# Routing from the query weights head by head, in a GLA, attention and PEER layer

## The chip, the cores and the metric

The kernel runs on one core of a Trainium2 chip. The metric is the device time of one execution in microseconds (us). Three executions of the kernel before took 3267.19 to 3274.29 us, with a median of 3273.51. One further execution was profiled; it took 3278.39 us, and its trace spans 3276.6 us.

## The reference

One layer on 1024 prompt rows and 32 sample rows (the sample has a cache of 1024 past rows), all in float32:

```
h = rmsnorm(x, g1);  z = h @ w_in                     # q, k, v, gates of two mixers
log_a = log_sigmoid(z_lr @ w_gla_a2 + b_gla_a) / 16   # gate logits of GLA (lowrank 16)
logf  = log_sigmoid(z_ff + b_fox_f)                   # forget gate of the attention
x = x + concat[GLA(z, log_a), attention(z, logf)] @ w_out
h = rmsnorm(x, g2)                                    # PEER:
q = (h @ w_q).reshape(rows, 8 heads, 2, 128)
s = einsum(q, subkeys)                                # 2 x 128 scores per head
16 experts of each head: top 16 of the sums of the top 16 of both halves
x = x + sum over the 128 experts e of a row: softmax_e * gelu(u_e . h) * v_e
```

The expert table has 16384 rows of u and v, 1024 floats each.

## The kernel before

Rows are worked in nine tiles: tiles 0 to 7 are 128 prompt rows each, tile 8 is the sample (its 32 rows four times over). `BATCHES = [[0], [1, 2], [3, 4], [5, 6], [7, 8]]` says which tiles share a pass over the weights.

Each engine runs one program made of two generators. The **front** works, batch by batch, through `mix_front` (projections with the 12 chunks of w_in, gates), `gla`, `attend`, `project` (4 chunks of w_out) and `route` (8 chunks, one for each PEER head). The **back** has 1056 slots. In each slot GpSimd (POOL L731) gathers for every row of a tile one expert's [u | v], 1 MB, into `uv_ring`, which has 8 slots; VectorE (DVE L1677) forms the dot products with u; ScalarE (ACT) makes gelu and a diagonal matrix of the coefficients; TensorE (PE L1315) adds the weighted v into `ps_acc`, or VectorE does it (L1691). A slot of the ring is free again when its sum is done. `drive` interleaves the two: first `PROLOGUE` steps of the front (all of batch 0 up to its first routed head), then in front of each slot as many steps as the table of `front_plan` says. So batch b+1 is mixed and routed while the experts of batch b are gathered.

The weights come as chunks of 1 MB into two buffers, `weight_chunk`. All loads are issued by SyncE (SP) in one order written by hand, and a chunk's load waits until PE has used the chunk two before it. With the first chunk of a batch come its rows twice: turned (`rows_T`) and as they are (`mix_rows`); both add to one semaphore, `x_in`.

The route does not multiply by w_q. In batch 0 the kernel folds w_q and the subkeys of a head into one 1024 x 256 matrix: SP loads w_q turned into `uv_ring` (L694) and the subkeys (L691), PE multiplies them (`fold_keys`, L1038, 32 calls placed between the steps of `gla` and `attend` of tile 0), ACT copies the results (`fold_out`, L761), and SP stores them to a scratch tensor in DRAM (L702), 16 times 512 KB. From there `chunk` reads a head's matrix, and a unit of the route (one tile, one head) is eight matrix products of rows_T with it (L1286). Behind a unit, ACT copies the 256 scores (L948), DVE picks the 16 experts and ACT writes their numbers to `expert_index` (L927), for which the gathers wait.

For the sample, `cache` (L665) loads the past keys and values over those of the prompt: K in one transfer of 2 MB when tile 7's scores are done, three small ones, and V in one of 2 MB when tile 7's last value is done. PE waits for all of them (`cache_in`) ahead of the first score of tile 8 (L1164).

Of the kernel before, what the change touches and what calls it, by code (L numbers as in the profile page):

```python
# [54 lines left out]
CW = 2 * DKEY  # L55
PAIRS = 6
# [18 lines left out]
FOLDS = 4 * PH  # L75
# [68 lines left out]

def route_steps(ts):
    return UNIT * (PH * len(ts) - 1) + UNIT_ENDS
# [71 lines left out]
def front_plan():  # L218
# [7 lines left out]
    for ts in BATCHES:  # L226
# [13 lines left out]
        for i, t in enumerate(ts):  # L240
            for j in range(PH):
                m = j * n + i
                due.append((base + UNIT * m + UNIT_ENDS, SLOTS * t + slots_of(t) // PH * j))
# [57 lines left out]
def stream(nc, ctx, io, dram):  # L301
# [20 lines left out]
    wa = sb("w_gate", [LR, GATES])  # L322
    ba = sb("b_gate", [P, GATES])
    bf = sb("b_forget", [P, FH])
# [14 lines left out]
    xT = [sb(f"rows_T{i}", [P, KD, P]) for i in range(NB)]  # L339
# [3 lines left out]
    zs = [sb(f"z_small{i}", [P, LR + FH]) for i in range(NB)]  # L343
# [10 lines left out]
    own = sb("mixing_or_attention", [P, 5440])  # L354
# [14 lines left out]
    lrT = [part(1056 + P * i, P)[0:LR] for i in range(NB)]  # L369
# [12 lines left out]
    s1 = [part(3648 + 256 * b, 2, NKEY) for b in range(2)]  # L382
    s2 = part(4160, 2, NKEY)
    cand = part(4416, TOPK, TOPK)
    cand2 = part(4672, TOPK, TOPK)
    hot = own[:, 4928:5440].rearrange("p (k c i) -> p k c i", k=TOPK, c=2)
# [43 lines left out]
    wb = [sb(f"weight_chunk{b}", [P, 2 * D]) for b in range(WBUF)]  # L430
# [4 lines left out]

    subkeys = sums[:].rearrange("p b d -> p (b d)")
    folded = [h2[:], diag[:].rearrange("p r q -> p (r q)")]
# [9 lines left out]
    la_ps = [Q_flat[i][:, 0:GATES] for i in range(NB)]  # L447
    bT_ps = [Q_flat[i][:, 0:GP * P].rearrange("p (i t) -> p i t", i=GP) for i in range(NB)]
    cT_ps = [Q_flat[i][0:NC_ROWS, 256:384] for i in range(NB)]
    lrT_ps = [Q_flat[i][0:LR, 384:512] for i in range(NB)]  # L450
# [8 lines left out]
    x_in = [sem(f"x_loaded{i}") for i in range(NB)]  # L459
    res_in = [sem(f"x_residual_loaded{i}") for i in range(NB)]  # L460
    wb_in = [sem(f"weight_chunk_loaded{b}") for b in range(WBUF)]
    init = sem("inited")

# [4 lines left out]
    zs_mm = sem("z_small_projected")  # L468
    zs_ev = sem("z_small_in_sbuf")
    z_mm = sem("z_projected")  # L470
    z_ev = sem("z_in_sbuf")
    lr_t = sem("lowrank_transposed")
    lr_ev = sem("lowrank_T_ready")
# [52 lines left out]
    sub_in = sem("subkeys_loaded")  # L526
    wq_in = [sem(f"peer_q_head_loaded{h}") for h in range(PH)]
    f_mm = sem("keys_folded")
    f_ev = sem("keys_folded_in_sbuf")
    f_st = [sem(f"keys_folded_landed{b}") for b in range(2)]  # L530

    cache_in = sem("cache_loaded")
# [61 lines left out]
    EARLY, LATE = 10, 6  # L594
# [3 lines left out]
    def _(sp):  # L598
        def chunk(bi, c):
# [11 lines left out]
            j = c - IN_CH - OUT_CH  # L611
            if c < IN_CH:
                src = dram["w_in_chunks"][c]
            elif j < 0:
                src = dram["w_out"][c - IN_CH]
            else:
                if bi == 0:
                    for half in range(2):
                        sp.wait_ge(f_st[half], 16 * (j + 1))
                src = dram["keys_w"][j]  # L620
            sp.dma_start(wb[b][:], src).then_inc(wb_in[b], 16)

        def turned_rows(bi, ts):
            if bi:
                sp.wait_ge(s_mm, units_before(bi))
            for i, t in enumerate(ts):
                sp.dma_start(xT[i][:].rearrange("p k t -> p (k t)"), dram["xT"][t]).then_inc(x_in[i], 16)

        def rows(bi, ts):
            if bi:  # L630
                sp.wait_ge(q_t, fills_before(ts[0]))
            for i, t in enumerate(ts):
                sp.dma_start(mix[i][:], dram["xr"][t]).then_inc(x_in[i], 16)
# [30 lines left out]
        def cache():  # L664

            sp.wait_ge(at_mm, FH * TILES)
            sp.dma_start(kT[:, :, 0:PAST], dram["kT_past"]).then_inc(cache_in, 16)
            sp.wait_ge(past_st, 16)
            for x in range(PARTS):
                sp.dma_start(negc[x * PART_ROWS:x * PART_ROWS + FH, 0:PAST].rearrange("h (n t) -> h n t", t=P),  # L670
                             dram["negc_past"][:, x, :].rearrange("(n h) t -> h n t", h=FH)).then_inc(cache_in, 16)
            sp.wait_ge(pv, prob_quad(TILES, 0, 0))
            sp.wait_ge(v_st, 16 * TILES)
            sp.dma_start(v[:, 0:PB, :], io["cache_fox_v"].rearrange("(n p) c -> p n c", p=P)).then_inc(cache_in, 16)

        for bi, ts in enumerate(BATCHES):
            if ts[0] == TILES:
                cache()
            if bi == 0:
# [3 lines left out]
                chunk(bi, 0)  # L683
            else:
                chunk(bi, 0)
                turned_rows(bi, ts)
            rows(bi, ts)
# [17 lines left out]
            if TILES in ts and ts[0] != TILES:  # L705
# [12 lines left out]
    def _(pool):  # L718
        pool.memset(own[:], 0.0).then_inc(init, 1)
# [1074 lines left out]
```

## Time and profile before

| | |
|---|---|
| median of 3 executions | 3273.51 us (3267.19 to 3274.29) |
| profiled execution | 3278.39 us, span of its trace 3276.6 us |
| busy share of the span | PE 81%, DVE 77%, ACT 45%, POOL 39% |
| moved by DMA | 1282 MB, of it 1107 MB gathers; mean 391 GB/s |
| granted clock of PE, mean | 0.914 |

Busy shares are means over the span. Up to 179.63 us no expert is gathered; from there on gathers, mixing and routing run side by side.

### The profile page before, as it was taken

Reading aid. Unit: us, or ns where it says so; the run is one execution under the profiler, and the core shown is the slowest. Engines: PE = TensorE matmul, PEld = TensorE weight load, DVE = VectorE, ACT = ScalarE, POOL = GpSimd, SP = SyncE. Lnnn points to the kernel's source line nnn. Section 1 sums busy time; section 2 is a strip of 40 time slices with the busy share of each in tenths; the row PEclk is TensorE's granted clock in tenths of the full one; section 3 lists DMA queues with packets and bytes.
Section 4 is the critical chain, followed back from the end, with each engine's and each line's share of the span. In section 5 each row is a group of like instructions: output and inputs, shape, how many; then the busy total and the mean of one; then the engine's idle time right before and its main releaser. Section 6 shows DMA issues by size and latency. Waiting matters only on the chain. (4 is left out here: it accounts for less than half of the span.)

```text
span 3276.6 us, 33939 instructions
## 1 busy us (share of the span) xinstructions
PE 2649.4 (81%) x9229; PEld 1570.0 (48%) x9229; DVE 2535.2 (77%) x5535; ACT 1482.7 (45%) x3915; POOL 1285.2 (39%) x1061
## 2 busy tenths in 40 slices
PE   6868778887886888887977898777987879877867
PEld 5746546443563455444643455444653435433422
DVE  1288797999658877998668787998668767888964
ACT  1444364444326663444235664444235644444432
POOL 0024332444434444433444444343444434444443
PEclk9988867999899999998998999998999989989989
DMA  8489988999999999999999999999999989999998
GB/s 324 173 343 394 397 335 314 408 416 413 389 421 415 385 414 412 414 422 398 422 421 384 386 421 421 412 416 374 418 421 394 406 335 404 421 421 417 399 421 354
DMA packets 188183, 1282.37 MB, mean 391 GB/s; under 512 B 24040, under 2 KB 25848, under 8 KB 36312
## 3 DMA queue, kind: packets, MB, share of 16 engines
q0 software_dynamic: 152064, 1107.36, 82.7%
q1 hardware_dynamic: 31160, 166.84, 12.7%
q10 hardware_dynamic: 4768, 6.00, 0.5%
q8 instruction: 73, 1.20, 0.1%
q14 instruction: 118, 0.97, 0.1%
HBM read 1262.74 MB, written 17.38 MB: 391 GB/s over the span
## 5 line engine op out<-in xcount | busy, mean ns | idle before, releaser
L731 POOL DMA_INDIRECT uv_ring<-in_peer_uv,expert_index x1056 | 1280.3, 1212 | 1968.7 <-PE ps_acc L1315 1482.2
L1315 PE MATMUL ps_acc<-uv_ring,coef_diag 128*128 128x512 f32 x2728 | 1430.1, 665 | 476.5 <-ACT coef_diag L1006 448.2
L1677 DVE CUSTOM_DVE_ANT_0 uv_ring<-uv_ring,h_rows 128x1024 f32<-128x1024 f32 x1056 | 1281.3, 1220 | 357.3 <-DMA uv_ring<-in_peer_uv,expert_index 349.9
L1315 PEld LDWEIGHTS ps_acc<-uv_ring,coef_diag 128*128 128x128 f32 x2728 | 543.7, 210 | 1164.1 <-ACT coef_diag L1006 621.0
L1001 ACT ACTIVATE gelu_u_dot_h<-u_dot_h 128x2 f32<-128x2 f32 x528 | 107.3, 203 | 1425.5 <-DVE u_dot_h L1677 1416.7
L1691 DVE SCALAR_TENSOR_TENSOR v_sums<-uv_ring,coefficients,v_sums 128x1024 f32<-128x1024 f32 x366 | 469.4, 1282 | 31.2 <-ACT coefficients L1008 31.2
L1097 PE MATMUL ps_scores<-weight_chunk,rows_T 128*128 128x256 f32 x1728 | 404.2, 390 | 21.3 <-DMA weight_chunk<-in_w_in_chunks 21.2
L1097 PEld LDWEIGHTS ps_scores<-weight_chunk,rows_T 128*128 128x128 f32 x1728 | 335.7, 196 | 100.5 <-issue 29.2
L1286 PE MATMUL ps_scores<-weight_chunk,rows_T 128*128 128x256 f32 x1152 | 262.8, 382 | 2.6 <-DMA weight_chunk<-scratch_keys_w 1.8
L1006 ACT ACTIVATE coef_diag<-coef_diag,gelu_u_dot_h 128x128 f32<-128x128 f32 x682 | 253.6, 397 | 16.6
L1286 PEld LDWEIGHTS ps_scores<-weight_chunk,rows_T 128*128 128x128 f32 x1152 | 220.7, 192 | 63.3 <-issue 34.2
L998 ACT ACTIVATE coef_diag<-ident,expert_weight 128x128 f32<-128x128 f32 x650 | 236.4, 388 | 0.3
L1001 ACT ACT_TABLE_LOAD x173 | 222.0, 1283 | 11.9 <-DVE u_dot_h L1677 8.9
L1164 PE MATMUL ps_scores<-k_pairs_T,mixing_or_attention 64*128 64x512 f32 (+4 forms) x240 | 119.9, 583 | 29.6 <-issue 17.8
L1526 DVE TENSOR_REDUCE neg_max<-ps_scores 128x1 f32<-128x128 f32 (+8 forms) x72 | 58.3, 811 | 103.6 <-PE ps_scores L1167 100.1
L1254 PE MATMUL ps_scores<-weight_chunk,rows_T 128*128 128x256 f32 x576 | 133.4, 389 | 5.2 <-DMA weight_chunk<-in_w_out_chunks 4.3
L1254 PEld LDWEIGHTS ps_scores<-weight_chunk,rows_T 128*128 128x128 f32 x576 | 112.0, 196 | 31.7 <-issue 8.5
L1181 PEld LDWEIGHTS ps_out<-v_rows,mixing_or_attention 128*128 128x128 f32 x720 | 99.3, 209 | 28.6 <-issue 21.3
L1181 PE MATMUL ps_out<-v_rows,mixing_or_attention 128*128 128x64 f32 x720 | 100.0, 289 | 4.9 <-ACT mixing_or_attention L884 4.7
L1008 ACT ACTIVATE coefficients<-gelu_u_dot_h,expert_weight 128x1 f32<-128x1 f32 x374 | 101.9, 280 | 1.2 <-ACT gelu_u_dot_h L1001 0.2
L961 ACT ACT_TABLE_LOAD x71 | 91.1, 1283 | 1.2
L1677 DVE DVE_READ_ACCUMULATOR2_ANT u_dot_h<- 128x1 f32 x1056 | 86.8, 82 | 0.0
(194 smaller groups left out, 2154.3 us busy)
## 6 DMA issues: line engine op xcount, KB each, us to landing
weight_chunk<-in_w_in_chunks SPq DMA_DIRECT2D x60, 1024.0 KB
weight_chunk<-scratch_keys_w SPq DMA_DIRECT2D x40, 1024.0 KB
weight_chunk<-in_w_out_chunks SPq DMA_DIRECT2D x20, 1024.0 KB
uv_ring<-in_peer_uv,expert_index POOLq DMA_INDIRECT x1056
uv_ring<-in_w_peer_q_T SPq DMA_DIRECT2D x8, 1024.0 KB, 9.4
rows_T<-in_x_T SPq DMA_DIRECT2D x9, 512.0 KB
mix_rows<-in_x_rows SPq DMA_DIRECT2D x9, 512.0 KB
x_mid<-in_x_rows SPq DMA_DIRECT2D x9, 512.0 KB
```

The costliest lines, as they stand in the source:

```text
L731: pool.indirect_dma_start(out=ring[:, s % RING, :], out_offset=None, in_=dram["uv"], in_offset=bass.IndirectOffsetOnAxis(ap=idx[:, t % IDX ...
L998: act.activation(diag[:, (GRP * g + n) % RING, :], matrix[:], ACT.Copy, scale=gw[:, t % IDX, i + n:i + n + 1]).then_inc(dgw, 1)
L1001: act.activation(gel[:, g % 2, :], dots[:, g % 2, :], ACT.Gelu).then_inc(geld, 1)
L1006: act.activation(diag[:, r, :], diag[:, r, :], ACT.Copy, scale=gel[:, g % 2, n:n + 1]).then_inc(dgd, 1)
L1097: mm = pe.matmul(S[:, lo:lo + CW], xT[i][:, k, :], wb[chunk % WBUF][:, k * CW:(k + 1) * CW], start=(k == 0), stop=(k == KD - 1), skip_grou ...
L1164: pe.matmul(S[:, lo + x:lo + y], fqT[a:a + FD, pair, :], kT[a:a + FD, pair, x:y], start=True, stop=False)
L1181: mm = pe.matmul(O[:, h, :], pT[k % 2][0:blocks[n], n - 4 * q, :], v[0:blocks[n], n, h * FD:(h + 1) * FD], start=(n == 0), stop=(n == len( ...
L1254: mm = pe.matmul(S[:, 512 * (step % 3):512 * (step % 3) + CW], xT[i][:, k, :], wb[chunk % WBUF][:, k * CW:(k + 1) * CW], start=(k == 0), s ...
L1286: mm = pe.matmul(S[:, 512 * (m % 3):512 * (m % 3) + CW], xT[i][:, k, :], wb[chunk % WBUF][:, k * CW:(k + 1) * CW], start=(k == 0), stop=(k ...
L1315: mm = pe.matmul(acc[:, c, :], diag[:, r, :], ring[:, r, D + c * 512:D + (c + 1) * 512], start=first, stop=False, skip_group_check=True)
L1677: dve.tensor_tensor_reduce(out=ring[:, s % RING, 0:D], in0=ring[:, s % RING, 0:D], in1=h2[:], scale=1.0, scalar=0.0, op0=ALU.mult, op1=ALU ...
L1691: dve.scalar_tensor_tensor(out=sums[:, b, :], in0=ring[:, (GRP * g + x) % RING, D:], scalar=coef[:, g % 2, x:x + 1], in1=so_far, op0=ALU.m ...
```

## The change

The fold goes, with its loads, its stores and its scratch tensor. The chunk of a head now holds the head's columns of w_q and its subkeys, 128 x 2304 floats instead of 128 x 2048. The route of a head has two stages. First PE multiplies with the w_q columns as the stationary operand and the rows of all tiles of the batch as the moving one, once for each half of the key; ACT copies the query (`pq_ps` to `pqT`). Then each unit is two products of a query half with the subkeys. The numbers of steps of the route go from 154 to 145 for a batch of one tile (in `PROLOGUE` from 131 to 140) and from 273 to 290 for two.

Three more edits come with it. The small projection is made turned, with its weights stationary, so that the transposition of the lowrank part, one copy and one addition for each tile go. `x_in` is split in two, so that DVE's L1375 waits for the turned rows alone; the plain rows of the next batch are requested behind the sixth of the eight chunks of the route, and the turned ones when the last query is done. The sample's K comes in four transfers, each when two heads of tile 7 have scored, V in two halves, each when four heads of tile 7 have their values; PE waits for the K of a head ahead of its scores and for its half of V ahead of its value.

```diff
-SCORES_AT, CHAIN_AT, KEYS_AT, EXP_AT = 10, 14, 21, 25
-NUMBER_AT, INVERSE_AT, WEIGH_AT = 29, 29, 32
+SCORES_AT, CHAIN_AT, KEYS_AT, EXP_AT = 6, 10, 17, 21
+NUMBER_AT, INVERSE_AT, WEIGH_AT = 25, 25, 28
+def query_at(ts, c):
+    return UNIT // 2 * c * len(ts) // 2
+def turn_at(ts):
+    return query_at(ts, 1) + UNIT // 2 * len(ts) // 2 + 2
+def unit_at(ts):
+    return turn_at(ts) + 3
...
     @block.sync
...
             else:
-                if bi == 0:
-                    for half in range(2):
-                        sp.wait_ge(f_st[half], 16 * (j + 1))
-                src = dram["keys_w"][j]
-            sp.dma_start(wb[b][:], src).then_inc(wb_in[b], 16)
+                sp.dma_start(wb[b][:], dram["w_q"][c - IN_CH - OUT_CH]).then_inc(wb_in[b], 16)
         def turned_rows(bi, ts):
             if bi:
-                sp.wait_ge(s_mm, units_before(bi))
+                sp.wait_ge(pq_mm, 2 * PH * bi)
...
         def cache():
-            sp.wait_ge(at_mm, FH * TILES)
-            sp.dma_start(kT[:, :, 0:PAST], dram["kT_past"]).then_inc(cache_in, 16)
+            for x in range(FH // 2):
+                sp.wait_ge(at_mm, FH * (TILES - 1) + 2 * (x + 1))
+                sp.dma_start(kT[:, x, 0:PAST], dram["kT_past"][:, x, :]).then_inc(cache_k[x], 16)
...
-            sp.wait_ge(pv, prob_quad(TILES, 0, 0))
             sp.wait_ge(v_st, 16 * TILES)
-            sp.dma_start(v[:, 0:PB, :], io["cache_fox_v"].rearrange("(n p) c -> p n c", p=P)).then_inc(cache_in, 16)
+            for x in range(2):
+                half = slice(FH // 2 * FD * x, FH // 2 * FD * (x + 1))
+                sp.wait_ge(pv, prob_quad(TILES - 1, FH // 2 * (x + 1) - 1, quads(TILES - 1) - 1) + 1)
+                sp.dma_start(v[:, 0:PB, half], io["cache_fox_v"][:, half].rearrange("(n p) c -> p n c", p=P)).then_inc(cache_v[x], 16)
...
             for c in range(1, IN_CH):
                 chunk(bi, c)
-                if bi == 0 and c == 3:
-                    sp.dma_start(subkeys, dram["subkeys_T"].rearrange("p a k -> p (a k)")).then_inc(sub_in, 16)
-                if bi == 0 and c >= IN_CH - PH:
-                    h = c - (IN_CH - PH)
-                    sp.dma_start(ring[:, h, :], dram["w_qT"][h]).then_inc(wq_in[h], 16)
...
-                for x in range(2 * PH):
-                    sp.wait_ge(f_ev, 2 * (x + 1))
-                    sp.dma_start(dram["keys_w"][x // 2][:, x % 2 * D:(x % 2 + 1) * D], folded[x % 2]).then_inc(f_st[x % 2], 16)
...
             for c in range(IN_CH + OUT_CH + WBUF, CHUNKS):
                 chunk(bi, c)
+                if c == CHUNKS - 3 and bi + 1 < len(BATCHES):
+                    rows(bi + 1, BATCHES[bi + 1])
...
     @block.scalar
...
         def route(bi, ts):
...
+                j, r = divmod(step - turn_at(ts), UNIT * len(ts))
+                if r == 0 and 0 <= j < PH:
+                    q = PH * bi + j
+                    act.wait_ge(pq_mm, 2 * (q + 1))
+                    if j >= 2:
+                        act.wait_ge(s_mm, base + (j - 1) * len(ts))
+                    act.activation(pqT[q % 2][:, :, 0:len(ts) * P], pq_ps[q % 2][:, :, 0:len(ts) * P], ACT.Copy).then_inc(pq_ev, 1)
...
     @block.tensor
...
         def route(bi, ts):
...
-                    for k in range(KD):
-                        mm = pe.matmul(S[:, 512 * (m % 3):512 * (m % 3) + CW], xT[i][:, k, :], wb[chunk % WBUF][:, k * CW:(k + 1) * CW],
-                                       start=(k == 0), stop=(k == KD - 1))
+                for c in range(2):
+                    j, r = divmod(step - query_at(ts, c), UNIT * n)
+                    if r == 0 and 0 <= j < PH:
...
+                        if c == 0:
+                            pe.wait_ge(wb_in[chunk % WBUF], 16 * (chunk // WBUF + 1))
...
+                                pe.wait_ge(pq_ev, q - 1)
+                        for k in range(KD):
+                            mm = pe.matmul(pq_ps[q % 2][:, c, 0:n * P], wb[chunk % WBUF][:, k * CW + c * DKEY:k * CW + (c + 1) * DKEY],
+                                           xT_all[:, k, 0:n, :], start=(k == 0), stop=(k == KD - 1), skip_group_check=True)
+                        mm.then_inc(pq_mm, 1)
...
+                    pe.wait_ge(pq_ev, q + 1)
...
+                    for c in range(2):
+                        lo = 512 * (m % 3) + c * NKEY
+                        mm = pe.matmul(S[:, lo:lo + NKEY], pqT[q % 2][:, c, i * P:(i + 1) * P],
+                                       wb[chunk % WBUF][:, KD * CW + c * NKEY:KD * CW + (c + 1) * NKEY], start=True, stop=True, skip_group_check=True)
```

The order of instructions shows the change at three places. SP's queue in the projections of batch 0, of before (the pair L621, L694 comes eight times in a row, and behind the w_out chunks follow the sixteen stores L702):

```order
L621 DMA weight_chunk<-in_w_in_chunks 128x2048 x3
L691 DMA v_sums<-in_subkeys_T 128x2048
L621 DMA weight_chunk<-in_w_in_chunks 128x2048
L694 DMA uv_ring<-in_w_peer_q_T 128x2048
L621 DMA weight_chunk<-in_w_in_chunks 128x2048
L694 DMA uv_ring<-in_w_peer_q_T 128x2048
```

and of the changed kernel, from the first chunk to the two of w_out:

```order
L624 DMA weight_chunk<-in_w_in_chunks 128x2048
L640 DMA mix_rows<-in_x_rows 128x1024
L624 DMA weight_chunk<-in_w_in_chunks 128x2048 x11
L626 DMA weight_chunk<-in_w_out_chunks 128x2048 x2
L702 DMA scratch_negc_past<-past_neg_c_parts 64x384
```

Between the chunks of w_in nothing stands any more. PE in the attention of tile 0, of before (scores of a head L1164 to L1167, a turned probability block L1174, the value L1181, the fold L1038):

```order
L1038 MATMUL ps_acc<-v_sums,uv_ring 128x128 x16
L1164 MATMUL ps_scores<-k_pairs_T,mixing_or_attention 128x128
L1165 MATMUL ps_scores<-neg_c_parts_rows,head_of_parts 128x128
L1167 MATMUL ps_scores<-causal_neg,ident_b 128x128
L1038 MATMUL ps_acc<-v_sums,uv_ring 128x128 x12
```

and of the changed kernel, the first two heads:

```order
L1137 MATMUL ps_scores<-k_pairs_T,mixing_or_attention 128x128
L1138 MATMUL ps_scores<-neg_c_parts_rows,head_of_parts 128x128
L1140 MATMUL ps_scores<-causal_neg,ident_b 128x128
L1137 MATMUL ps_scores<-k_pairs_T,mixing_or_attention 128x128
L1138 MATMUL ps_scores<-neg_c_parts_rows,head_of_parts 128x128
```

The products of the fold between two heads are gone. PE in the route of batch 0, of before, from the last step of the projection (four units, the first sums, and so on):

```order
L1265 MATMUL ps_turn<-ident,mix_rows 128x128 x8
L1286 MATMUL ps_scores<-weight_chunk,rows_T 128x256 x32
L1315 MATMUL ps_acc<-uv_ring,coef_diag 128x512 x4
L1286 MATMUL ps_scores<-weight_chunk,rows_T 128x256 x8
L1315 MATMUL ps_acc<-uv_ring,coef_diag 128x512 x6
```

and of the changed kernel (a query L1259, a unit's scores L1274, sums L1301):

```order
L1239 MATMUL ps_turn<-ident,mix_rows 128x128 x8
L1259 MATMUL ps_turn<-rows_T,weight_chunk 128x128 x16
L1274 MATMUL ps_scores<-weight_chunk,mixing_or_attention 128x128 x2
L1259 MATMUL ps_turn<-rows_T,weight_chunk 128x128 x16
L1274 MATMUL ps_scores<-weight_chunk,mixing_or_attention 128x128 x2
L1259 MATMUL ps_turn<-rows_T,weight_chunk 128x128 x16
```

A unit that was eight products of 256 columns is now sixteen of 128 and two behind a copy of ACT's.

## Rows read from the trace of the kernel before

**Rows 1.** Windows by stage: length, busy time (count), granted clock, DMA share, GB/s.

```profile
core 0: us, PE busy (x) PEld busy (x) DVE busy (x) ACT busy (x) POOL busy (x), PEclk, DMA share, GB/s
0.00:16.50 16.50, 3.31 (x16) 3.35 (x16) 3.31 (x9) 0.00 (x0) 4.84 (x5) 1.00 0.80 258
16.50:79.53 63.03, 50.45 (x209) 40.52 (x208) 8.38 (x37) 12.43 (x19) 0.00 (x0) 0.97 0.88 343
79.53:129.72 50.19, 46.55 (x389) 42.33 (x389) 17.04 (x47) 29.91 (x63) 0.00 (x0) 0.97 0.46 181
129.72:136.57 6.85, 4.68 (x27) 3.40 (x25) 1.77 (x5) 4.25 (x18) 0.00 (x0) 0.84 0.66 230
136.57:165.21 28.64, 20.87 (x80) 16.90 (x81) 3.13 (x6) 5.11 (x8) 0.00 (x0) 0.80 0.42 147
165.21:179.63 14.42, 12.56 (x50) 10.53 (x51) 8.22 (x34) 3.27 (x10) 0.00 (x1) 0.89 0.42 147
179.63:3276.60 3096.97, 2511.00 (x8464) 1453.02 (x8462) 2493.32 (x5398) 1427.73 (x3799) 1280.34 (x1056) 0.91 0.98 400
```

**Rows 2.** Window inside the routing of batch 2, same columns.

```profile
1250.00:1460.00 210.00, 170.58 (x478) 92.39 (x477) 196.10 (x541) 99.60 (x297) 87.13 (x74) 0.93 1.01 415
```

**Rows 3.** Timeline of DVE, the first rows: start, length, what, [idle before, releaser].

```profile
11.81 1.22 DVE L1375 TENSOR_TENSOR rows_T<-rows_T,g_norm 128x1024 f32<-128x1024 f32 x1 [8.79 <-DMA mix_rows<-in_x_rows]
```

**Rows 4.** Timeline of PE, the fifth and the last chunk of w_in.

```profile
36.32 3.72 PE L1097 MATMUL ps_scores<-weight_chunk,rows_T 128*128 128x256 f32 x16 [0.75 <-DMA weight_chunk<-in_w_in_chunks]
...
75.04 3.72 PE L1097 MATMUL ps_scores<-weight_chunk,rows_T 128*128 128x256 f32 x16 [1.21 <-DMA weight_chunk<-in_w_in_chunks]
```

**Rows 5.** The page's list of DMA issues: count, KB each, us to landing.

```profile
uv_ring<-in_w_peer_q_T SPq DMA_DIRECT2D x8, 1024.0 KB, 9.4
```

**Rows 6.** Timelines of SP and PE, the third and fourth chunk of w_out.

```profile
145.61 3.78 SPq L621 DMA_DIRECT2D weight_chunk<-in_w_out_chunks  x2
150.49 7.17 PE L1254 MATMUL ps_scores<-weight_chunk,rows_T 128*128 128x256 f32 x32 [1.47 <-DMA weight_chunk<-in_w_out_chunks]
```

**Rows 7.** Window of line L1038 alone, GLA and attention of tile 0.

```profile
79.53:136.57 57.04, 34.44 (x256) 31.58 (x256) 0.95 0.49 187
```

**Rows 8.** Line L761 by itself: duration ns min/median/max, first and last start.

```profile
L761 ACT ACTIVATE h_rows<-ps_acc x16: 572/597/628, 81.7 to 126.4; 128x512 f32<-128x512 f32 x16
```

**Rows 9.** Timeline of PE, the fold between two levels of the GLA.

```profile
93.96 1.16 PE L1038 MATMUL ps_acc<-v_sums,uv_ring 128*128 128x128 f32 x8
...
95.64 1.16 PE L1038 MATMUL ps_acc<-v_sums,uv_ring 128*128 128x128 f32 x8
```

**Rows 10.** Timelines of PE and DVE, attention of tile 0, heads 0 and 6 and the end.

```profile
104.35 3.93 PE L1038 MATMUL ps_acc<-v_sums,uv_ring 128*128 128x128 f32 x32
108.22 0.48 PE L1164 MATMUL ps_scores<-k_pairs_T,mixing_or_attention 64*128 64x128 f32 x2
...
131.74 0.48 PE L1164 MATMUL ps_scores<-k_pairs_T,mixing_or_attention 64*128 64x128 f32 x2
...
135.83 0.69 DVE L1532 TENSOR_TENSOR mix_rows<-ps_out,row_sums_inv 128x512 f32<-128x512 f32 x1 [1.41 <-PE ps_out L1181]
```

**Rows 11.** Timelines of ACT and POOL, the first unit's scores and the first gather.

```profile
170.55 0.38 ACT L948 ACTIVATE mixing_or_attention<-ps_scores 128x256 f32<-128x256 f32 x1 [5.41 <-PE ps_scores L1286]
179.63 1.08 POOL L731 DMA_INDIRECT uv_ring<-in_peer_uv,expert_index  x1 [174.25 <-ACT expert_index L927]
```

**Rows 12.** Line L1286 in batches 0 and 2: duration ns min/median/max, first and last start.

```profile
L1286 PE MATMUL ps_scores<-weight_chunk,rows_T x128: 379/379/767, 165.2 to 242.0; 128*128 128x256 f32 x128
...
L1286 PE MATMUL ps_scores<-weight_chunk,rows_T x224: 379/379/635, 1265.7 to 1469.7; 128*128 128x256 f32 x112
```

**Rows 13.** Timelines of SP and PE and a window, ahead of the sample's attention.

```profile
2608.05 0.42 SPq L674 DMA_DIRECT2D v_rows<-in_cache_fox_v  x1
2644.39 2.04 PE L1164 MATMUL ps_scores<-k_pairs_T,mixing_or_attention 64*128 64x512 f32 x2 [17.83 <-issue]
2640.00:2660.00 20.00, 15.61 (x38) 6.28 (x39) 8.45 (x11) 4.46 (x9) 4.71 (x4) 0.67 0.29 108
```

More of the change, by code:

```diff
@@ L55 @@
 CW = 2 * DKEY
+QW = KD * CW + 2 * NKEY
 PAIRS = 6
@@ L338, in stream @@
     xr = [sb(f"x_mid{i}", [P, D]) for i in range(NB)]
-    xT = [sb(f"rows_T{i}", [P, KD, P]) for i in range(NB)]
+    xT_all = sb("rows_T", [P, KD, NB, P])
+    xT = [xT_all[:, :, i, :] for i in range(NB)]
     mix = [sb(f"mix_rows{i}", [P, D]) for i in range(NB)]
@@ L368, in stream @@
     gl = [part(264 * (2 + i), GATES + FH) for i in range(NB)]
-    lrT = [part(1056 + P * i, P)[0:LR] for i in range(NB)]
+    zsT = [part(1056 + P * i, P)[0:LR + FH] for i in range(NB)]
     AT = part(1792, GH, P)
@@ L381, in stream @@
     fqT = part(3136, FH // 2, P)
[L382 to L386, printed above, removed]
+    s1 = [part(3136 + 256 * b, 2, NKEY) for b in range(2)]
+    s2 = part(3648, 2, NKEY)
+    cand = part(3904, TOPK, TOPK)
+    cand2 = part(4160, TOPK, TOPK)
+    hot = own[:, 4416:4928].rearrange("p (k c i) -> p k c i", k=TOPK, c=2)
+    pqT = [part(2112 + 2 * NB * P * b, 2, NB * P) for b in range(2)]
     qe = [sb(f"q_exp_b{a}", [P, GP, P]) for a in range(2)]
@@ L429, in stream @@
     coef = sb("coefficients", [P, 2, GRP])
-    wb = [sb(f"weight_chunk{b}", [P, 2 * D]) for b in range(WBUF)]
+    wb = [sb(f"weight_chunk{b}", [P, QW]) for b in range(WBUF)]
     ring = sb("uv_ring", [P, RING, 2 * D])
@@ L458, in stream @@
     late_in = sem("late_consts_loaded")
-    x_in = [sem(f"x_loaded{i}") for i in range(NB)]
+    xT_in = [sem(f"x_T_loaded{i}") for i in range(NB)]
+    xr_in = [sem(f"x_rows_loaded{i}") for i in range(NB)]
     res_in = [sem(f"x_residual_loaded{i}") for i in range(NB)]
@@ L524, in stream @@
     s_st = sem("gla_states_landed")
[L526 to L532, printed above, removed]
+    pq_mm = sem("peer_queries_done")
+    pq_ev = sem("peer_queries_T_ready")
+    cache_k = [sem(f"cache_keys_loaded{x}") for x in range(FH // 2)]
+    cache_c = sem("cache_neg_c_loaded")
+    cache_v = [sem(f"cache_values_loaded{x}") for x in range(2)]
     q_t = sem("quads_turned")
@@ L683, in _ @@
                 chunk(bi, 0)
+                rows(bi, ts)
             else:
@@ L1025, in _ @@
         pe.wait_ge(g1_in, 32)
-        def fold_keys(x):
-            if x >= FOLDS:
-                return
-            h, quarter = divmod(x, 4)
-            pe.wait_ge(wq_in[h], 16)
-            if x == 0:
-                pe.wait_ge(sub_in, 16)
-            wait(pe, f_ev, x - 1)
-            for y in range(4):
-                k, c = 2 * quarter + y // 2, y % 2
-                mm = pe.matmul(acc[:, x % 2, y * NKEY:(y + 1) * NKEY], ring[:, h, c * D + k * P:c * D + (k + 1) * P],
-                               subkeys[:, (2 * h + c) * NKEY:(2 * h + c + 1) * NKEY], start=True, stop=True)
-            mm.then_inc(f_mm, 1)
         def past():
@@ L1059, in mix_front @@
                         for k in range(KD):
[L1060 removed]
+                            mm = pe.matmul(zsT_ps[i], w_small[:, k, :], xT[i][:, k, :], start=(k == 0), stop=(k == KD - 1), skip_group_check=True)
                         mm.then_inc(zs_mm, 1)
[L1062 removed]
+                if step == n + 4:
                     if bi == 0:
@@ L1067, in mix_front @@
                         pe.wait_ge(zs_ev, t + 1)
-                        pe.transpose(lrT_ps[i], zs[i][:, 0:LR], ident[:]).then_inc(lr_t, 1)
-                if step == n + 5:
-                    for i, t in enumerate(ts):
-                        pe.wait_ge(lr_ev, t + 1)
-                        pe.matmul(la_ps[i], lrT[i], wa[:], start=True, stop=True).then_inc(la_mm, 1)
-                if step == n + 9:
+                        pe.matmul(la_ps[i], zsT[i], wa[:], start=True, stop=True).then_inc(la_mm, 1)
+                if step == n + 8:
                     for i, t in enumerate(ts):
```

143 lines of the change are left out of this document (59 added, 84 removed).

## Prediction

> **What bounds the kernel now.** I read the windows by stage first. From 179.63 us to the end the DMA engines are 0.98 busy and move 400 GB/s [rows 1]; inside a stage of routing their share is 1.01 at 415 GB/s, while DVE is busy 196.10 of 210 us and PE 170.58 [rows 2]. The gathers' bytes therefore set the pace of 3097 us, with DVE close behind. The reader is to see two places that they do not set: the 179.63 us ahead of the first gather, with DMA shares from 0.42 to 0.88 [rows 1], and a hole ahead of the sample's attention, where the share is 0.29 for 20 us [rows 13]. A change pays if it shortens the first, fills the second, or takes bytes from the rest; it costs if it adds bytes to the rest, or holds an engine back longer than the ring of eight slots (20 us at 2.5 us a gather, 1.05 MB at 415 GB/s) covers.
>
> **Ahead of the first gather: start and projections.** DVE's first row weighing waits for the plain rows until 11.81 us [rows 3]. It needs only the turned ones, which are requested first. The next bound is chunk 0; I take it at 12.2 us, where the 1.22 us of L1375 and 3.3 us of PE [rows 1, 3] behind data at some 7.5 us would also end, instead of 16.5: 4.3 us (bounds 0 and 4.6, all that stands between 11.81 and 16.5).
>
> The chunks of w_in then come at (75.04 - 36.32) / 7 = 5.5 us, of which PE works 3.72, and each waits for DMA [rows 4]: a chunk shares the engines with a transfer of turned w_q, which lands after 9.4 us [rows 5]. Alone, a chunk lands 4.9 us after its issue, as the third of w_out shows (145.61 to 150.49) [rows 6]. With two buffers a chunk then comes every (4.9 + 3.72) / 2 = 4.3 us, and twelve take 51.7 us: the projections end at about 64.2 instead of 78.8 us, **14.6 us** earlier with the start. The bounds are 8 us (no gain at the start, 4.8 us a chunk) and 16 us.
>
> **GLA and attention of tile 0.** Here the fold fills PE: 34.44 of 57.04 us [rows 7]. Between two levels of the GLA it takes 1.16 of 1.68 us, and the rows follow without a gap [rows 9], so PE paces them: seven levels less about 1.07 us net, 7.5 us. Ahead of head 0's scores PE folds for 3.93 us; I take 2 of them, since copies of the turned heads must end there too. Heads 0 to 5 with folds take from 108.22 to 131.74, 23.5 us; heads 6 and 7 and the tail without take 4.1 us [rows 10]. I give a head without fold 1.8 us (head 6 and 7 are quicker, but begin with their turns in the pipe), so 6 of them 11 us: 12.5 us less. Together **22 us**. Bounds: if PE's other work, DVE's and ACT's (less 32 copies of 0.597 us [rows 8]) stood wholly in series, 16.8 + 18.8 + 15.1 = 50.7 us would remain of 57.04 [rows 1, 7], a gain of 6; if the fold is all on the path, 34.
>
> The projection, 28.6 us at a clock of 0.80 [rows 1], has no fold in it and stays.
>
> **The first head.** Its scores were ready at 170.55, 5.3 us after the stage began; the first gather came 9.1 us later [rows 1, 11]. Now PE has 32 products of 128 columns instead of 16 of 256. The fold's rows are such products: 32 in 3.93 us [rows 10], against 3.72 for the 16 [rows 4], so about the same, at a cold clock double. Then a copy of ACT (0.38 us for 256 columns [rows 11]) with two hand-overs, and four products of 128 columns, 0.5 us warm and 1 cold. I add **2.5 us**, bounds 1.5 and 6.
>
> The first gather moves by -14.6 - 22 + 2.5 = **-34 us**, to about 145 (bounds -20 and -42). All of it counts, since behind it the gathers run into the DMA bound.
>
> **Bytes beside the gathers.** A chunk of the route grows by 128 x 256 x 4 = 131,072 bytes. Two of the 40 come ahead of the gathers; 38 x 131,072 = 4.98 MB at 415 GB/s [rows 2] are **+12 us**; I take 11, as some fall into holes. Bounds 0 and 12. The loads and stores of the fold, all ahead of the first gather, give nothing back here.
>
> **The sample's cache.** V is issued at 2608.05 and the first score of tile 8 starts at 2644.39, after 17.83 us of idle PE; the gathers run dry behind it, and 20 us at a share of 0.29 lose 14.2 us of DMA [rows 13]. "Issue" is no releaser; the only wait of that instruction on loads is `cache_in`, and V is the last of them. After the change the scores need K and the small transfers only, three of the four K pairs and the first V half come earlier, and the second V half (1 MB) has the time of four heads. I take **-13 us**, bounds 0 (the small transfers or K are the late ones) and -18.
>
> The Trainium skill speaks against splitting: "DMA: Bandwidth & Descriptors", section Bandwidth, wants at least 1 MiB in a transfer and gives each about 2 us of fixed cost. By that page four more transfers would be an estimated 8 us more; no row prices small loads beside gathers, and the sum goes without it.
>
> **Costed at nothing.** The turned small projection saves some 1.5 us of ACT and DVE for each tile, which lie in mixing beside the gathers. The plain rows requested early: no chunk waits for them, and they are the same bytes. The 40 query copies (about 0.6 us each, as a copy of 512 columns [rows 8]) go to ACT, 99.60 of 210 us busy [rows 2]. On PE a unit gains about 0.5 us by its score products, 36 us over 72 units, where PE idles 39 of 210 us [rows 2]: in batch 2 14 units of 16 products took 1265.7 to 1469.7 us, 15.4 us each [rows 12], so 2.9 us a unit. If this cover were gone, it would cost up to those 36 us.
>
> The new wait on PE is for `pq_ev`, ACT's copy, at the first unit of every head; behind it stand the sums L1315, for which POOL waits. It is placed three steps behind the copy's. The other is the chunk: its buffer is free when the scores of head j-2 are done, and it is wanted at the query of head j, in batch 0 19 steps later instead of 32. There eight units took 165.2 to 242.0 us [rows 12], 0.65 us a step, so 12.4 us, against a landing of 9.4 x 1.125 = 10.6 us beside other loads [rows 5]: barely in time; batches of two tiles have 27 steps of 15.4 / 16 us, 26 us.
>
> **Sum.** 3278.4 - 34 + 11 - 13 = 3242 for the profiled execution, which stood 4.9 us above the median of the runs: **3237 us**. Its own range is 3225 to 3249.
>
> **Rivals.**
> - *Half the prologue.* DVE's and ACT's chains pace the attention once the fold is gone: -17 instead of -34, 3254 us. For it: ACT and DVE have 34 us of work there [rows 1]; against: PE follows itself without gaps [rows 9, 10]. 0.12; a third of this with the next rival as well, 3267 us, within 0.2% of before.
> - *The hole stays*, because K or the small transfers are late, or V's halves of 1 KB rows land slowly: 3250 us. 0.09.
> - *The bytes cost nothing*, since DVE at 0.93 [rows 2] and not DMA limits the slots: 3226 us. 0.10.
> - *A colder PE.* Where the fold ends the granted clock falls from 0.97 to 0.84, and to 0.80 in the projection [rows 1]: nearer to the 1.2 GHz level the more PE waits. The 16.8 us of other work in GLA and attention would take up to as much again; with half of it on the path +8, 3245 us. 0.07. The Trainium skill has this as a rule ("TensorE: Matmul & The Clock Gate", section HAM oscillation): bursts that wait for data start cold each time.
> - *Slower.* PE's stop for the query copy or the chunk, once a head, holds the sums behind it. A unit has 2.9 - 0.5 = 2.4 us of idle PE left [rows 2, 12], 4.8 a head of two units. Each microsecond beyond that is paid 40 times, and 36 us are to be lost: from stops of 5.7 us a head on the kernel is slower. At 6.8 us it is 3237 + 80 = 3317 us. For it: the chunk in batch 0 is barely in time; against: that is eight heads, the ring covers 20 us, and batches of two tiles have slack. 0.07.
>
> **How the numbers follow.** The forecast has 0.55. A measurement of this kernel can tell some 0.2%, 6.5 us. Faster is all but the slower rival (0.07) and the third of the first rival (0.04): 0.89. For 8 in 10 the range leaves out the slower rival and the worst of the first: 3213 (bytes free and a prologue of -42) to 3261.
>
> **What would show it.** First gather near 145 us; chunks of w_in at 4.3 us; attention of tile 0 in about 15 us; no DMA share below 0.9 over 20 us ahead of the sample's attention; DMA bytes in the gather phase 5 MB more, at a share as before. Wrong it would be if L1259 waited for its chunk, or POOL for the sums, longer than before in the windows of routing.

## The result and the profile after

Six runs of the changed kernel took 3256.04 to 3261.15 us, median 3259.71; six of the kernel before, 3267.19 to 3274.29, median 3272.81. The ratio is 0.995, 95% interval 0.9936 to 0.9963: 13 us faster by the medians, 12 to 21 by the interval. The forecast was 36 us faster (3237): right in sign, wrong in size. The time lies outside the forecast's own range (3225 to 3249) and at the upper end of the wide one (3213 to 3261). (One correction to the text on the change: its step numbers for a batch of one tile stand the wrong way round, the route grows from 145 to 154 steps.)

The profiled execution took 3259.53 us with a span of 3257.7, 18.9 less than before. Its windows by stage answer to [rows 1], same columns:

```profile
0.00:13.04 13.04, 3.51 (x16) 2.45 (x17) 3.31 (x9) 0.00 (x0) 4.82 (x6) 1.00 0.81 266
13.04:69.53 56.49, 48.20 (x207) 38.64 (x207) 8.29 (x36) 12.05 (x18) 0.00 (x0) 0.97 0.66 231
69.53:104.42 34.89, 26.09 (x159) 21.32 (x159) 18.48 (x52) 17.14 (x48) 0.00 (x0) 0.63 0.19 63
104.42:133.25 28.83, 21.11 (x81) 17.04 (x81) 3.13 (x6) 5.11 (x8) 0.00 (x0) 0.80 0.43 155
133.25:148.98 15.73, 14.26 (x104) 13.49 (x104) 8.22 (x34) 4.02 (x13) 0.00 (x1) 0.89 0.41 149
148.98:3257.70 3108.72, 2560.41 (x8832) 1494.30 (x8832) 2487.39 (x5386) 1450.95 (x3837) 1285.75 (x1056) 0.91 0.98 400
```

The first five lines end 30.7 us earlier than in [rows 1]: the projections end 10.0 us earlier, GLA and attention of tile 0 take 34.9 instead of 57.0 us, the project stage is the same, the first head takes 1.3 us more. The last line is the surprise. From the first gather to the end it takes 3108.7 us where it took 3097.0, so of 30.7 us won 11.7 are lost again. About as much was forecast for the new bytes, but a hole of 14 us should have been filled there.

Three timelines of the changed kernel, as in [rows 3, 4, 11] (of PE the third, the fifth and the last chunk of w_in):

```profile
8.16 1.23 DVE L1361 TENSOR_TENSOR rows_T<-rows_T,g_norm 128x1024 f32<-128x1024 f32 x1 [5.13 <-DMA w_in_small<-in_w_in_small]
...
24.33 5.22 PE L1072 MATMUL ps_scores<-weight_chunk,rows_T 128*128 128x256 f32 x16 [3.78 <-DMA weight_chunk<-in_w_in_chunks]
...
34.41 3.72 PE L1072 MATMUL ps_scores<-weight_chunk,rows_T 128*128 128x256 f32 x16 [0.57 <-DMA weight_chunk<-in_w_in_chunks]
...
65.03 3.72 PE L1072 MATMUL ps_scores<-weight_chunk,rows_T 128*128 128x256 f32 x16 [1.08 <-DMA weight_chunk<-in_w_in_chunks]
...
148.98 1.08 POOL L734 DMA_INDIRECT uv_ring<-in_peer_uv,expert_index  x1 [143.62 <-ACT expert_index L915]
```

To see where the gather phase loses, I cut both traces at the slots where the front changes stage, and took from the length of each window the time of its bytes at 415.5 GB/s, about the rate of [rows 2]. What is left is DMA time without bytes. Worked out so from windows (us; the last line is bytes of the whole phase):

```
attention of    before  changed  old table  batch 3 moved  table+1  new cache only  before, new table
tiles 1, 2       12.7    12.5      12.8        12.7         24.1        12.9            12.7
tiles 3, 4        2.5     1.6       2.5         4.0          3.7         2.8             1.3
tiles 5, 6        5.0    20.3       1.7         4.6          3.7         3.3            16.2
tiles 7, 8       20.5    12.3       3.2         8.7         10.0         3.7            29.1
all stages      101.6   100.3      70.3        78.6         99.8        80.1           117.7
MB             1236.1  1241.5    1241.9      1241.3       1241.9      1236.8          1236.9
```

The two columns on the left say it: bytes cost what was forecast, 5.4 MB or 13 us; the sample's hole (tiles 7, 8) shrinks by 8 us only; and the attention of tiles 5 and 6, which the change does not touch, loses 15. The other stages win some 7 together. The other columns are experiments below: the changed kernel with the table of before, with batch 3 alone moved back, and with the table of before one slot late; the kernel before with the new cache loads, and with the new table. Each column is one trace, of an execution that stood up to 8 us off the median of its kernel, so single figures tell little; the loss in tiles 5 and 6 does, since it comes back in every trace of a kernel with the new table (16 to 20 us in six traces) and in none of the eight with another one (1 to 5 us).

What happens there is seen on PE. Windows over the attention of tiles 5 and 6, of the kernel before and of the changed one:

```profile
1777.15:1937.94 160.79, 140.99 (x576) 75.74 (x575) 124.81 (x178) 110.32 (x232) 74.64 (x62) 0.96 1.00 402
```

```profile
1742.64:1914.04 171.40, 150.22 (x564) 77.96 (x562) 124.73 (x177) 107.47 (x223) 74.13 (x59) 0.87 0.93 367
```

PE is busy 9 us longer with no more instructions; DVE and ACT do the same work; the granted clock is 0.87 instead of 0.96. PE's timeline of the changed kernel, at some places in that window:

```profile
1743.33 1.99 PE L1301 MATMUL ps_acc<-uv_ring,coef_diag 128*128 128x512 f32 x4
1749.29 6.30 PE L1301 MATMUL ps_acc<-uv_ring,coef_diag 128*128 128x512 f32 x8 [3.97 <-ACT coef_diag L1000]
1755.43 1.05 PE L1126 MATMUL ps_out<-z_gla_v,mixing_or_attention 128*128 128x128 f32 x8
...
1762.51 3.78 PE L1301 MATMUL ps_acc<-uv_ring,coef_diag 128*128 128x512 f32 x4 [3.43 <-ACT coef_diag L1000]
...
1782.18 3.50 PE L1301 MATMUL ps_acc<-uv_ring,coef_diag 128*128 128x512 f32 x4 [0.90 <-ACT coef_diag L1000]
...
1806.56 1.98 PE L1301 MATMUL ps_acc<-uv_ring,coef_diag 128*128 128x512 f32 x4 [0.96 <-ACT coef_diag L1000]
...
1824.02 2.07 PE L1137 MATMUL ps_scores<-k_pairs_T,mixing_or_attention 64*128 64x512 f32 x2 [2.91 <-ACT mixing_or_attention L862]
...
1829.29 3.62 PE L1301 MATMUL ps_acc<-uv_ring,coef_diag 128*128 128x512 f32 x4
```

The same four products take 1.99 us ahead of a pause and 3.62 to 3.78 behind one of 2.9 to 3.4 us: PE is at the lower of its two clock levels, 1.2 instead of 2.4 GHz, just where it has to catch up. A long pause is not the only way there: at 1782.18 they take 3.50 us behind a wait of 0.90, and at 1806.56 only 1.98 behind one of 0.96. Behind the pause at 1824 POOL waits 10.33 us for a sum, and the DMA engines run dry; its timeline and a window:

```profile
1833.17 1.35 POOL L734 DMA_INDIRECT uv_ring<-in_peer_uv,expert_index  x1 [10.33 <-PE ps_acc L1301]
1828.00:1834.00 6.00, 6.00 (x23) 3.92 (x22) 4.81 (x7) 4.81 (x9) 0.83 (x1) 0.58 0.05 19
```

The pauses come from a ring of three engines, each of which takes its work in the order of its program. It is followed here for the second one, from 1759 to 1762.51: PE, late by its slow sums, gives the output of the GLA at 1755.43; ACT waits for it; DVE waits for ACT's next step, with the dot products of a gathered expert behind it; ACT waits for these; and PE waits 3.43 us for the coefficients that ACT makes of them. DVE's timeline ahead of the second pause:

```profile
1759.30 0.18 DVE L1494 RECIPROCAL o_rstd<-o_std 128x4 f32<-128x4 f32 x1 [4.35 <-ACT o_std L833]
...
1760.56 1.22 DVE L1662 CUSTOM_DVE_ANT_0 uv_ring<-uv_ring,h_rows 128x1024 f32<-128x1024 f32 x1
```

ACT, at the same time, waits for PE's output of the GLA and then for these dots:

```profile
1756.52 0.28 ACT L831 ACTIVATE mixing_or_attention<-ps_out 128x128 f32<-128x128 f32 x1 [3.06 <-PE ps_out L1126]
...
1761.82 0.20 ACT L995 ACTIVATE gelu_u_dot_h<-u_dot_h 128x2 f32<-128x2 f32 x1 [0.95 <-DVE u_dot_h L1662]
```

So in each engine a step of the front stands ahead of work of the back, and other engines wait for that work. Which step stands ahead of which slot is what the table of `front_plan` decides. The longer route shifts it: the attention of tiles 5 and 6 stood at slots 528 to 589, and stands at 525 to 584; that of 7 and 8 moves from 783 to 780.

### The profile page after: what moved, and what is told of

Same layout as the page of the kernel before. It is cut to its first block and busy times, and to the rows that moved or that the text cites. A ratio compares the mean times of both kernels' runs of the same rounds, so it can differ in the third digit from the quotient of the medians.

```text
span 3257.7 us, 34318 instructions
## 1 busy us (share of the span) xinstructions
PE 2673.6 (82%) x9396; PEld 1587.3 (49%) x9396; DVE 2528.8 (78%) x5522; ACT 1489.3 (46%) x3922; POOL 1290.6 (40%) x1062
## 5 line engine op out<-in xcount | busy, mean ns | idle before, releaser
L1301 PE MATMUL ps_acc<-uv_ring,coef_diag 128*128 128x512 f32 x2744 | 1455.7, 672 | 451.1 <-ACT coef_diag L1000 430.5
L1301 PEld LDWEIGHTS ps_acc<-uv_ring,coef_diag 128*128 128x128 f32 x2744 | 552.1, 212 | 1113.3 <-ACT coef_diag L1000 569.5
L1072 PE MATMUL ps_scores<-weight_chunk,rows_T 128*128 128x256 f32 x1728 | 395.3, 384 | 18.8 <-DMA weight_chunk<-in_w_in_chunks 18.7
L1072 PEld LDWEIGHTS ps_scores<-weight_chunk,rows_T 128*128 128x128 f32 x1728 | 329.1, 192 | 98.9 <-issue 32.7
L1259 PE MATMUL ps_turn<-rows_T,weight_chunk 128*128 128x256 f32 (+1 forms) x1280 | 265.6, 362 | 2.7 <-ACT rows_T L902 2.6
L1259 PEld LDWEIGHTS ps_turn<-rows_T,weight_chunk 128*128 128x128 f32 x1280 | 226.8, 194 | 54.5 <-issue 30.8
L1228 PE MATMUL ps_scores<-weight_chunk,rows_T 128*128 128x256 f32 x576 | 133.8, 391 | 4.6 <-DMA weight_chunk<-in_w_out_chunks 3.9
L1228 PEld LDWEIGHTS ps_scores<-weight_chunk,rows_T 128*128 128x128 f32 x576 | 113.0, 197 | 30.8 <-issue 8.8
```

The lines of the kernel that those rows point to most:

```text
L1072: mm = pe.matmul(S[:, lo:lo + CW], xT[i][:, k, :], wb[chunk % WBUF][:, k * CW:(k + 1) * CW], start=(k == 0), stop=(k == KD - 1), skip_grou ...
L1228: mm = pe.matmul(S[:, 512 * (step % 3):512 * (step % 3) + CW], xT[i][:, k, :], wb[chunk % WBUF][:, k * CW:(k + 1) * CW], start=(k == 0), s ...
L1259: mm = pe.matmul(pq_ps[q % 2][:, c, 0:n * P], wb[chunk % WBUF][:, k * CW + c * DKEY:k * CW + (c + 1) * DKEY], xT_all[:, k, 0:n, :], start= ...
L1301: mm = pe.matmul(acc[:, c, :], diag[:, r, :], ring[:, r, D + c * 512:D + (c + 1) * 512], start=first, stop=False, skip_group_check=True)
```

## The experiments

All ratios are to the kernel before on the same chip; its medians there were 3276.0 to 3276.3 us, so that 0.995, the changed kernel's ratio, is 3260.

**The layout of the turned rows.** The query needs both tiles' columns side by side, so `rows_T` is one tile of [row block, tile, column] and a load writes pieces of 512 bytes. The page lists 10,944 more packets under 2 KB than before. My first theory was that these cost the missing DMA time. First the changed kernel with pieces of 4 KB:

```diff
+                for x in range(2):
+                    half = slice(KD // 2 * x, KD // 2 * (x + 1))
+                    sp.dma_start(xT_all[:, half].rearrange("p k i t -> p (k i t)"), dram["xT2"][bi - 1][:, D * x:D * (x + 1)]).then_inc(xT_in[x], 16)
```

> The changed kernel, with the turned rows of a two-tile batch loaded in pieces of 4 KB (half the row blocks of both tiles in each of two transfers) instead of 512 bytes; DVE waits for both. Nothing else differs. If the small pieces take the DMA time that the bytes do not explain (23.5 us more DMA busy time in the gather phase for 5 MB, of which 12 are the bytes'), this is 5 to 12 us faster than the changed kernel: 3248 to 3255 us. If the missing gain is a matter of where waits fall, it stays at 3260 within 3.

Measured: 3259.30 us, ratio 0.9955 (0.9939 to 0.9972). The same as the changed kernel; the theory falls. Then the layout alone, in the kernel before:

```diff
-    xT = [sb(f"rows_T{i}", [P, KD, P]) for i in range(NB)]
+    xT_all = sb("rows_T", [P, KD, NB, P])
+    xT = [xT_all[:, :, i, :] for i in range(NB)]
```

> The kernel before, with only the layout of the turned rows of the changed kernel (both tiles interleaved, so that a load writes 512-byte pieces). If the pieces cost DMA time: 5 to 12 us slower than before, 3278 to 3285 us. Otherwise 3273 within 3.

Measured: 3324.27 us, ratio 1.0147 (1.0121 to 1.0172), 48 us slower: far more than DMA time explains, and nothing in the changed kernel. SP's and DVE's timelines at the entry of batch 2 show why, first of this experiment, then of the changed kernel:

```profile
804.02 1.27 SPq L628 DMA_DIRECT2D rows_T<-in_x_T  x2
846.79 2.47 DVE L1376 TENSOR_TENSOR rows_T<-rows_T,g_norm 128x1024 f32<-128x1024 f32 x2 [19.50 <-DMA mix_rows<-in_x_rows]
```

```profile
747.63 1.26 SPq L634 DMA_DIRECT2D rows_T<-in_x_T  x2
801.73 2.36 DVE L1361 TENSOR_TENSOR rows_T<-rows_T,g_norm 128x1024 f32<-128x1024 f32 x2
```

With the old request DVE stands 19.5 us in front of the rows, and the dots behind it. (`x_in` counts turned and plain rows; the plain ones, queued behind, came last.) [rows 3] is the only place where the kernel before waits so. In the changed kernel the turned rows are requested 54 us ahead and DVE does not wait. So I put the request alone back to where it was, `sp.wait_ge(s_mm, units_before(bi))` for `sp.wait_ge(pq_mm, 2 * PH * bi)`:

> The changed kernel, with the turned rows of the next batch requested as before, when the last unit has its scores, instead of when the last query is done. In the kernel before, 512-byte pieces made these rows arrive after DVE wanted them (19.5 us of waiting at one batch's entry, 48 us in all). If the earlier request is what hides this in the changed kernel: 30 to 50 us slower than the changed kernel, 3290 to 3310 us. If they arrive in time anyway: 3260 within 4.

Measured: 3292.47 us, ratio 1.0043 (1.0028 to 1.0059), 33 us slower than the changed kernel (30 by the ratios). Its DVE waits 48.9 us in all for the turned rows. The earlier request is what pays for the layout.

**Bytes.** The changed kernel with `dram["w_q"]` of 2048 columns and `wb[...][:, c * NKEY:(c + 1) * NKEY]` in place of the subkeys:

> The changed kernel without its subkeys: a chunk of the route is 128 x 2048 floats again, and 256 columns of w_q stand in for the subkeys, so the choice of experts is another one. It takes the 5 MB out of the gather phase and nothing else. If the phase is bound by DMA time: 12 us faster than the changed kernel, 3248 us. If DVE or PE set the pace of the slots: 3260 within 3.

Measured: 3249.66 us, ratio 0.9922 (0.9901 to 0.9942). 10 us: DMA time binds, and the term of +11 stands, though loosely, since this interval just overlaps that of the changed kernel (0.9936 to 0.9963).

**The sample's cache.** The kernel before with the new `cache` and its waits, and the changed kernel with the old ones:

> The kernel before, with only the new loads of the sample's cache (four K transfers, two V halves, waits by head). If the hole of 14 us ahead of the sample's attention is filled for good: 13 us faster than before, 3260 us. If the time is given back behind it (in the changed kernel the lead of 14 us at slot 832 has shrunk to 5 at slot 848): 5 us faster or less, 3268 to 3273.

> The changed kernel with the sample's cache loaded as before (K in one transfer, V in one, all awaited ahead of the first score). If the new loads are worth what they brought to the kernel before (16 us): 16 us slower than the changed kernel, 3276 us. If part of it is given back in the changed kernel (its lead shrinks from 16 to 9 us behind the hole): 5 to 10 us slower, 3265 to 3270.

Measured: 3259.69 us, ratio 0.9953 (0.9935 to 0.9972), 16 us faster than before; and 3279.77 us, ratio 1.0008 (0.9993 to 1.0023), 20 us slower than the changed kernel. The cache alone brings as much as the whole change. So all the rest of it, with some 30 us won ahead of the first gather, nets nothing.

**The table.** The plan was worked out with the other kernel's step counts, and each front step mapped to its like; the route, longer or shorter, is stretched over the same slots. Of the edit to the changed kernel:

```diff
-        steps(route_steps(ts), ROUTE_STEP, ROUTING)
+        steps(plan_steps(ts), ROUTE_STEP, ROUTING)
...
-                due.append((base + unit_at(ts) + UNIT * m + UNIT_ENDS, SLOTS * t + slots_of(t) // PH * j))
+                due.append((base + UNIT * m + 33, SLOTS * t + slots_of(t) // PH * j))
...
+    return first, [max(first, at(f)) for f in upto], at(len(weight)), beside
```

> The changed kernel, with the table that says how many steps of the front stand ahead of each slot taken from the kernel before: every step of mixing stands at the slot where it stood before, the longer routes are stretched into the same slots, and VectorE has its 374 sums again. If the missing gain went where the table moved the attention of tiles 5 to 8 by 3 to 5 slots (15 us of DMA idle more in tiles 5 and 6, some 8 in tiles 7 and 8), this is 15 to 23 us faster than the changed kernel: 3237 to 3245 us, and the attention of tiles 5 and 6 takes about 166 us instead of 173.5. If the attention is slower for a cause inside it (its buffers, the clock), it stays at 3260 within 4.

> The kernel before, with the changed kernel's table: its mixing stands 3 to 5 slots earlier. If the place of the steps costs the time: 10 to 20 us slower than before, 3283 to 3293 us on this measure (3273 before), with the loss in the attention of tiles 5 and 6. Otherwise 3273 within 4.

Measured: 3241.74 us, ratio 0.989 (0.9869 to 0.9912), and 3300.72 us, ratio 1.0082 (1.0058 to 1.0106). The table alone is worth 18 us in the changed kernel and 25 in the kernel before, more than expected there. The attention of tiles 5 and 6 in the window of its slots, first of the changed kernel with the old table, then of the kernel before with the new one:

```profile
1753.80:1910.50 156.70, 136.81 (x576) 73.17 (x575) 124.87 (x178) 110.09 (x232) 75.83 (x62) 0.99 1.01 411
1772.32:1941.49 169.17, 146.71 (x564) 76.62 (x562) 124.63 (x177) 108.31 (x227) 72.84 (x60) 0.89 0.95 377
```

With the old table PE works 13.4 us less than in the changed kernel, for no fewer products, at a clock of 0.99. Its waits for ACT add up to nearly as much (19 us here, 21 there), but the longest is 2.4 us instead of 4.0. PE's longest groups of waits in these two windows (total, times, longest), of the old table and of the changed kernel:

```profile
PE ps_acc L1323 <- ACT coef_diag L1022: 13.5, 13, 2.4
```

```profile
PE ps_acc L1301 <- ACT coef_diag L1000: 14.3, 8, 4.0
```

To see whether this is local, the changed kernel kept its own table except for 96 slots of batch 3, which take their steps (`THEN`) from the old one:

```diff
+for s, f in enumerate(THEN, 510):
+    UPTO[s] = max(UPTO[s - 1], f)
```

> The changed kernel with its own table, except that batch 3, from the GLA of tile 6 to its projection, takes the slots it had before (attention of tiles 5 and 6 at slots 528 to 589 instead of 525 to 584). If the loss is local, made in that attention by where its steps fall between the slots, the 15 us of DMA idle in it go and all else stays: 3243 to 3249 us. If the old table wins by its sum over all stages, or by the 4 more sums on VectorE, 3256 or more.

Measured: 3239.14 us, ratio 0.989 (0.9876 to 0.9904). Moving that attention by 3 to 5 slots, with the GLA of tile 6 ahead of it and the projection behind it, brings the whole difference, more than expected; the 374 or 370 sums of VectorE do not matter (370 here). One pause of 3.1 us is still there, and the clock of that stage is 0.92, but only 4.6 us of DMA time are lost: a single pause need not cost much.

Then the old table one and two slots late, `[upto[max(0, s - 1)] for s in range(NS)]`, and with 2:

> The changed kernel with the table of the kernel before, every step one slot later. The sums and the gelu come once in two slots, so one slot turns odd and even places around. If the place against this pair of slots matters, pauses of PE of 3 to 4 us come back at some attention, and with them stretches at half the clock: 8 to 25 us slower than with the table itself (3242), 3250 to 3267 us. If the old table is better for another reason (later steps, less pressed), 3242 within 4.

> The same, every step two slots later, so that odd and even places stay as they were. If the place within the pair of slots is all that matters: 3242 within 4, as with the table itself. If any move of the steps against the stream of gathers can bring the pauses back: slower by 8 or more.

Measured: 3263.22 us, ratio 0.9954 (0.9939 to 0.9968), and 3244.12 us, ratio 0.9903 (0.9889 to 0.9917). One slot costs 21 us, two nothing that can be told, as the pair of slots would have it. But the loss is elsewhere: tiles 5 and 6 stay at 3.7 us, and the attention of tiles 1 and 2 goes from 12.8 to 24.1. A window of that stage, of the table one slot late:

```profile
450.00:480.00 30.00, 23.02 (x79) 14.90 (x78) 22.71 (x33) 17.28 (x38) 9.46 (x8) 0.50 0.70 256
```

The granted clock is 0.50, the lower level, throughout. An odd slot is thus not bad for every attention; which places are good for which tile I can only find by trying.

Last, the old table with the 4 KB pieces:

> The changed kernel with the table of the kernel before, and the turned rows loaded in pieces of 4 KB. The pieces alone brought nothing measurable to the changed kernel. If DMA time is what is left, the 8,192 fewer small pieces bring a few us: 3236 to 3241. If they are hidden, 3242 within 4.

Measured: 3240.58 us, ratio 0.9886 (0.9871 to 0.9901): no difference that can be told from the old table alone. This and the two versions at 0.989 beat both kernels, by 1.1% and 0.6%.

## Why the prediction was wrong

- **Ahead of the first gather** (-34 forecast, -30.7 in this trace): right, a little large. The trace is a favourable one: the ten traces with the new code there have the first gather at 149.0 to 156.0 us, the four with the old code at 179.6 to 180.8, on average 28 us apart. The chunks of w_in come every 4.4 us from 34.41 to 65.03, as worked out (4.3); but the start runs into a wait of 3.8 us for the third chunk that I had not listed, and the projections end at 69.5, not 64.2 (the terms given there, 12.2 and 51.7, add up to 63.9). GLA and attention of tile 0 took 22.1 us less, for a term of 22, but this agreement is luck. Up to the first score the gain is 5.8 us (7.5 and 2 forecast), behind it 16.4 (12.5 forecast). The windows, split at the first score, of before and of the changed kernel:

```profile
79.53:108.22 28.69, 27.17 (x247) 24.84 (x247) 15.58 (x42) 19.59 (x40) 0.00 (x0) 1.00 0.46 175
108.22:136.57 28.35, 24.06 (x169) 20.89 (x168) 3.23 (x10) 14.57 (x41) 0.00 (x0) 0.90 0.51 198
```

```profile
69.53:92.43 22.90, 15.00 (x102) 12.84 (x102) 14.90 (x41) 10.71 (x24) 0.00 (x0) 0.63 0.28 95
92.43:104.42 11.99, 11.09 (x57) 8.49 (x57) 3.58 (x12) 6.43 (x25) 0.00 (x0) 0.64 0.01 1
```

  The rival of the colder PE came true in its mechanism: the clock is 0.63 and 0.64 here. In the attention PE is busy 11.09 of 11.99 us, so it paced that part at the lower clock; what this cost is not shown. The Trainium skill has a rule ("TensorE: Matmul & The Clock Gate", section HAM oscillation) that bursts behind a wait for data start cold. The rows show it here behind a wait for ACT, first before, then in the changed kernel, the same eight products:

```profile
82.88 0.72 PE L1125 MATMUL ps_scores<-mixing_or_attention 64*128 64x128 f32 x8 [0.89 <-ACT mixing_or_attention L824]
```

```profile
72.38 1.23 PE L1100 MATMUL ps_scores<-mixing_or_attention 64*128 64x128 f32 x8 [2.19 <-ACT mixing_or_attention L814]
```

  The first head cost 1.3 us, not 2.5.
- **Bytes** (+11): right, 10 us by the runs, with a wide interval.
- **Cache** (-13): right in the mechanism, somewhat small: 16 us in the kernel before, 20 in the changed one. In the changed kernel's own table part of it was lost again: the DMA share is 0.80 over 2640 to 2660 us, where at least 0.9 was to be seen, though PE waits for no load there any more. V's halves did land slowly, as the rival had it (the trace gives 46.2 us from request to landing), but in time. The Trainium skill gives a transfer about 2 us of fixed cost ("DMA: Bandwidth & Descriptors", section Latency and other measured facts, not Bandwidth as the prediction has it). No run here singles that cost out.
- **The step that failed** is the sentence "All of it counts, since behind it the gathers run into the DMA bound", with the list of what was costed at nothing. I treated the 3097 us behind the first gather as a stream of bytes with two named exceptions. But the change makes the route longer by 17 steps for two tiles, the table is worked out anew, and the attention of tiles 3 to 8 stands 3 to 5 slots earlier. In that of tiles 5 and 6 PE is busy 141 of 161 us even before, and there the new places brought pauses of 3 to 4 us, a clock of 0.87 and gathers that ran dry. This cost 18 to 21 us by the runs with the old table or with batch 3 alone moved back, and was no term of the sum, nor a rival. With it taken out the ratio is 0.989, which is the forecast's (3237 / 3273.5); that they meet so well is in part luck, since a smaller gain ahead of the first gather (28 for 34) and a larger one of the cache (16 to 20 for 13) make up for each other.
- **Also missed:** the 512-byte pieces of the turned rows. I costed the requests of the next batch's rows as the same bytes moved; in fact the earlier one hides a layout that without it costs 33 us.
- **The slower rival** did not come: in all of the trace L1259 waits 0.5 us for its chunk, and in a window inside the routing of batch 2 in both kernels, 1250 to 1460 us, POOL waits for sums as before. The rows of before and of the changed kernel (total, times, longest):

```profile
POOL uv_ring L731 <- PE ps_acc L1315: 112.9, 50, 7.5
```

```profile
POOL uv_ring L734 <- PE ps_acc L1301: 114.7, 51, 6.1
```

- The traces differ by 18.9 us and the medians by 13.1. The difference of some 5.6 us is no effect of the change: the profiled execution of before stood that far above its six-run median, that of the changed kernel at its own. (The range's lower end, 3213, needs more than the two causes it names: bytes free and a prologue of -42 give 3218.)

Shown by runs is that the table costs the time, and that the places of batch 3 do. That the pauses set the clock, and the clock the loss, is read from the order of the rows; no run held the clock up through a pause, and four products took 3.50 us behind a wait of 0.90 too. It also stays open what makes a place a good one.

## What to carry to other kernels

Where one table or planner interleaves two streams of work, price its whole output: a change in the length of one stage moves every later stage against the other stream, and a move of a few slots (18 to 25 us) was here worth more than the whole edit had brought (13 us). When a change gains less than it should, cut both traces at the stages' boundaries, take out the bytes, and look for a stage that the change does not touch. Try the old table with the new kernel before judging the edit.

## What was not expected of the hardware

Four products of 128 x 512 took 1.9 to 2.0 us, and 3.6 to 3.8 behind a pause of 2.9 to 3.4 us; but 3.50 also behind a wait of 0.90. Loads of 512 KB in pieces of 512 bytes, beside gathers, landed 27.8 to 45.3 us after their request, in pieces of 4 KB 7.2 to 9.8 us after it; yet eight such loads, with their 8,192 small pieces, cost no time that a run could tell (ratios 0.995 and, in pieces of 4 KB, 0.9955), as long as they were requested early enough.
